# A hybrid decoder layer: the embeddings' product moved from the gate blocks into the second tile's gathers

### What is the reference?

```python
for i in range(DEPTH):
    ...
    h = h + jnp.concatenate([y_conv, y_m], axis=-1) @ w_out[i]
    h = h + peer(rmsnorm(h, norm_ffn_g[i]), peer_wq[i], peer_keys[i], peer_u[i], peer_v[i])
    g = jax.nn.sigmoid(rmsnorm(h, norm_ple_g[i]) @ ple_w_gate[i])
    h = h + g * (p[i] @ ple_w_proj[i])
return rmsnorm(h, norm_final_g)

def block(args):                     # in peer: the experts of 128 tokens
    xt, it, gt = args
    u = u_tab[it]
    a = jnp.einsum('thkd,td->thk', u, xt)
    w = jax.nn.gelu(a, approximate=False) * gt
    return jnp.einsum('thk,thkd->td', w, v_tab[it])
```

### Which lines change?

The projection weights are loaded in four pieces of 512 KB into an unused part of `scores1`, each as soon as the products of the piece before are done. TensorE multiplies each piece for both tiles of tokens between two groups of four slots in the second tile's gathers (eight pieces of work), into PSUM banks 1 to 3. ScalarE copies each result to SBUF, into the space of `raw[0]` and `raw[1]`. As that space is taken, the gate weights of blocks 1 to 3 stream through two `u` buffers in place of `raw[0]` and `raw[1]`. VectorE multiplies the sigmoids with the copy in SBUF in place of PSUM, and the gate blocks hold only the gate products.

```diff
--- before.py
+++ after.py
@@ -62,6 +62,7 @@
 DOTS_AHEAD = 8
 FIRST_PARTS = 5
 BY_BOTH = (0, 3)
+PROJ_GROUP = GROUPS + 13
 PLE_EARLY = {148: 0, 152: 1, 158: 2, 164: 3}
 BY_VECTOR = SLOTS_ALL - 12
 IN_U_RING = range(SLOTS_ALL - 8, SLOTS_ALL - 4)
@@ -146,7 +147,8 @@
         v_rows = [big[:, (G + (i + V_AHEAD) % G) * D + 24:(G + (i + V_AHEAD) % G + 1) * D + 24] for i in range(G)]
         spare = v_rows[V_AHEAD]
         g_rows = u_rows[0]
-        wp = big[:, 2 * D:2 * D + PT * D].rearrange("p (k n) -> p k n", k=PT)
+        late_raw = [u_rows[2 + i].rearrange("p (k n) -> p k n", k=KQ) for i in range(2)] + raw[2:]
+        projected = [raw[t].rearrange("p k n -> p (k n)") for t in range(TT)]
         q_heads = [spare[:, i * 4 * S:(i + 1) * 4 * S].rearrange("p (c t) -> p c t", t=S)
                    for i in range(2)]
         sig = [[spare[:, (2 * b + t) * NB:(2 * b + t + 1) * NB] for t in range(TT)] for b in range(2)]
@@ -155,6 +157,7 @@
         scores1 = sb("scores1", [P, 24, NK])
         ple_rows = scores1[:, 0:D // NK, :].rearrange("p a n -> p (a n)")
         tmp = sb("tmp", [P, 1024])
+        wp_part = scores1[:, D // NK:, :].rearrange("p a n -> p (a n)").rearrange("p (k n) -> p k n", k=PT)
 
         pw = scores0[:, :, :, :].rearrange("p a h s -> p (a h) s")
         diag_e = scores1[:, 0:TT * H, :]
@@ -289,7 +292,8 @@
         diag_ready = sem("diag_ready")
         v_added = sem("v_added")
         peer_out = sem("peer_out")
-        ple_mm = sem("ple_mm")
+        proj_mm = sem("proj_mm")
+        proj_out = sem("proj_out")
         gate_mm = sem("gate_mm")
         sig_out = sem("sig_out")
         ple_used = sem("ple_used")
@@ -337,17 +341,17 @@
             sp.dma_start(p_raw, p.rearrange("(a t) c -> t a c", t=P)).then_inc(small_in[4], 16)
             sp.dma_start(keys_raw, keys.rearrange("a n c -> n a c")).then_inc(small_in[5], 16)
 
-            def load(slot, n, src, quarter, col):
+            def load(slot, n, src, quarter, col, raw=raw):
 
                 sp.wait_ge(lo_ready, n * HALVES + HALVES)
                 sp.sem_inc(passed_s, 1)
                 sp.dma_start(raw[slot], src.rearrange("(k p) n -> p k n", p=P)
                              [:, quarter * KQ:(quarter + 1) * KQ, bass.ds(col, NB)]).then_inc(raw_in[slot], 16)
 
-            def stream(src, at, blocks, block0, order=ORDER_IN):
+            def stream(src, at, blocks, block0, order=ORDER_IN, raw=raw):
                 with sp.Fori(0, blocks) as i:
                     for j, quarter in enumerate(order):
-                        load(j, i * RING + (block0 * RING + j), src, quarter, i * NB + at)
+                        load(j, i * RING + (block0 * RING + j), src, quarter, i * NB + at, raw)
 
             stream(w_in, Q_AT, 8, 0)
             stream(w_in, B_AT, 6, 8)
@@ -360,13 +364,18 @@
             sp.dma_start(ple_rows, g_ple.to_broadcast([P, D])).then_inc(gain_in[2], 16)
             for j in range(2):
                 load(j, PLE0 * RING + j, w_gate, j, 0)
+            sp.wait_ge(chosen, PAIRS)
+            for m in range(BLOCKS_PLE):
+                if m:
+                    sp.wait_ge(proj_mm, m * TT)
+                sp.dma_start(wp_part, w_proj.rearrange("(k p) n -> p k n", p=P)[:, :, m * NB:(m + 1) * NB])\
+                    .then_inc(wp_in, 16)
             sp.wait_ge(v_used, G + TT * SLOTS)
             sp.wait_ge(v_added, SLOTS_ALL - BY_VECTOR)
-            sp.dma_start(wp, w_proj.rearrange("(k p) n -> p k n", p=P)).then_inc(wp_in, 16)
             for j in range(2, RING):
                 load(j, PLE0 * RING + j, w_gate, j, 0)
             sp.dma_start(g_rows, g_final.to_broadcast([P, D])).then_inc(final_in, 16)
-            stream(w_gate, NB, BLOCKS_PLE - 1, PLE0 + 1)
+            stream(w_gate, NB, BLOCKS_PLE - 1, PLE0 + 1, raw=late_raw)
             for t in range(TT):
                 for n, half in enumerate((slice(0, D // 2), slice(D // 2, D))):
                     sp.wait_ge(out_ready, 2 * t + n + 1)
@@ -395,7 +404,7 @@
             pool.iota(iota16[:, :], pattern=[[1, TOPK]], base=0, channel_multiplier=0,
                       allow_small_or_imprecise_dtypes=True).then_inc(consts, 1)
 
-            def make_lo(n, slot, parts=range(HALVES)):
+            def make_lo(n, slot, parts=range(HALVES), raw=raw):
 
                 for part in parts:
                     buffer = (HALVES * slot + part) % SPLIT
@@ -463,7 +472,7 @@
                 make_lo(PLE0 * RING + j, j)
             with pool.Fori(PLE0 + 1, PLE0 + BLOCKS_PLE) as i:
                 for j in range(RING):
-                    make_lo(i * RING + j, j)
+                    make_lo(i * RING + j, j, raw=late_raw)
 
 
         @block.tensor
@@ -737,7 +746,19 @@
                         wait_half(0, PLE0, j)
                         token_half(0, 0, j, j // HALVES)
                         add_rows(1, GROUPS + 8 + j, GROUPS + 9 + j)
-                    add_rows(1, GROUPS + 8 + SPLIT, BY_VECTOR // G)
+                    add_rows(1, GROUPS + 8 + SPLIT, PROJ_GROUP)
+                    for n in range(BLOCKS_PLE * TT):
+                        m, t_of = n // TT, n % TT
+                        if t_of == 0:
+                            pe.wait_ge(wp_in, (m + 1) * 16)
+                        if n >= 3:
+                            pe.wait_ge(proj_out, n - 3 + 1)
+                        for k in range(PT):
+                            last = nc.tensor.matmul(ps[1 + n % 3][:, :], pT[:, k, t_of * P:(t_of + 1) * P],
+                                                    wp_part[:, k, :], start=(k == 0), stop=(k == PT - 1))
+                        last.then_inc(proj_mm, 1)
+                        add_rows(1, PROJ_GROUP + n, PROJ_GROUP + n + 1)
+                    add_rows(1, PROJ_GROUP + BLOCKS_PLE * TT, BY_VECTOR // G)
                     for k in range(BY_VECTOR, SLOTS_ALL):
                         v_landed(pe, k)
                         pe.wait_ge(diag_ready, k + 1)
@@ -751,13 +772,6 @@
             pe.wait_ge(xT_v, 3 * 8)
             for m in range(BLOCKS_PLE):
                 b = m % 2
-                pe.wait_ge(ple_used, 2 * (m + 1))
-                pe.wait_ge(wp_in, 16)
-                for t in range(TT):
-                    for k in range(PT):
-                        last = nc.tensor.matmul(ps[4 + 2 * b + t][:, :], pT[:, k, t * P:(t + 1) * P],
-                                                wp[:, k, m * NB:(m + 1) * NB], start=(k == 0), stop=(k == PT - 1))
-                last.then_inc(ple_mm, 1)
                 pe.wait_ge(sig_out, 2 * (m + 1))
                 if m < BLOCKS_PLE - 1:
                     token_block(b, 0, PLE0 + m, tile0_has=0 if m else SPLIT)
@@ -810,7 +824,7 @@
                                          ps[s][:, :].rearrange("p (k t) -> p k t", k=4), ACT.Copy)\
                         .then_inc(xT_a, 1)
 
-            def make_hi(turn, n, slot, parts=range(HALVES)):
+            def make_hi(turn, n, slot, parts=range(HALVES), raw=raw):
 
                 act.wait_ge(raw_in[slot], turn * 16 + 16)
                 for part in parts:
@@ -818,9 +832,9 @@
                     nc.scalar.activation(w_hi[(HALVES * slot + part) % SPLIT][:, :, :],
                                          raw[slot][:, part * KH:(part + 1) * KH, :], ACT.Copy).then_inc(hi_ready, 1)
 
-            def hi_quarters(first, last):
+            def hi_quarters(first, last, raw=raw):
                 for n in range(first, last):
-                    make_hi(n // RING, n, n % RING)
+                    make_hi(n // RING, n, n % RING, raw=raw)
 
             def hi_blocks(first, last):
                 with act.Fori(first, last) as i:
@@ -976,6 +990,13 @@
                     hi_quarters(PLE0 * RING, PLE0 * RING + 2)
                 if k == SLOTS + 15:
                     transposes_hi(2, range(4))
+                n, more = divmod(k - G * PROJ_GROUP, G)
+                if more == 2 and 0 <= n < BLOCKS_PLE * TT:
+                    if n == 0:
+                        act.wait_ge(lo_ready, HALVES * RING + HALVES * (PLE0 * RING + 2))
+                    act.wait_ge(proj_mm, n + 1)
+                    nc.scalar.activation(projected[n % TT][:, n // TT * NB:(n // TT + 1) * NB],
+                                         ps[1 + n % 3][:, :], ACT.Copy).then_inc(proj_out, 1)
             load_table(ACT.Sqrt)
             sums_squared(1)
             transposes_hi(2, range(4, 8))
@@ -984,14 +1005,16 @@
                 nc.scalar.activation(sig[m % 2][t], ps[2 * (m % 2) + t][:, :], ACT.Sigmoid).then_inc(sig_out, 1)
 
             q0 = PLE0 * RING
-            hi_quarters(q0 + 2, q0 + RING + 2)
+            hi_quarters(q0 + 2, q0 + RING)
+            hi_quarters(q0 + RING, q0 + RING + 2, late_raw)
             for m in range(BLOCKS_PLE - 1):
                 act.wait_ge(half_used, through(PLE0 + m))
                 if m >= 2:
                     act.wait_ge(ple_added, 2 * (m - 1))
                 for t in range(TT):
                     sigmoid(m, t)
```

(12 more changed lines are left out.)

### Where does the old version spend its time?

How to read it: one execution, slowest core, us unless ns; L and a number is a source line. 1 busy time by engine, 2 the same in 40 slices (tenths; PEclk the granted TensorE clock), 3 DMA queues, 4 the chain that set the end, 5 groups by cost and what they waited for, 6 DMA issues and landing times.

```text
span 1970.0 us, 17545 instructions
## 1 busy us (share of the span) xinstructions
PE 1605.8 (82%) x6223; PEld 967.4 (49%) x6223; DVE 973.3 (49%) x1526; ACT 340.1 (17%) x493; POOL 1041.6 (53%) x730
## 2 busy tenths in 40 slices
PE   7999999998997777777777777877887777777798
PEld 6988899877983222222222232332332222222376
DVE  3021320802587666666666566656555555545512
ACT  4334533344430000000000000110000000000144
POOL 4878587785885333443333443446643434333185
PEclk8999999998999999999999999999999999999899
DMA  8555455554489999999999999999999999999852
GB/s 272 174 166 177 132 194 182 169 171 155 171 304 423 421 422 421 422 421 422 421 421 420 419 421 421 421 421 421 420 422 422 421 422 420 421 422 417 321 184 86
DMA packets 133595, 659.05 MB, mean 335 GB/s; under 512 B 12300, under 2 KB 12580, under 8 KB 66980
## 3 DMA queue, kind: packets, MB, share of 16 engines
q0 software_dynamic: 73728, 536.90, 65.7%
q1 hardware_dynamic: 59668, 120.94, 18.1%
q10 hardware_dynamic: 144, 0.52, 0.1%
HBM read 656.23 MB, written 2.10 MB: 334 GB/s over the span
## 4 chain that ended last, share of the span: by engine, by line
DMA 43%; PE 40%; issue 8%; DVE 6%; POOL 2%; ACT 1%; SPq 1%; DVEq 0%; POOLq 0%
DMA big<-in_peer_u,expert 37%; PE ps L721 9%; PE ps L505 5%; PE ps L509 5%; PE ps L507 5%; DMA big<-in_peer_v,expert 5%; PE ps L518 4%; PE ps L522 4%; PE ps L520 4%; DVE big L1354 3%; POOL big L428 1%; PE ps L758 1%; DVE big L1209 0%; DMA big<-in_peer_keys 0%; SPq L335 0%
## 5 line engine op out<-in xcount | busy, mean ns | idle before, releaser
L1354 DVE CUSTOM_DVE_ANT_0 big<-big,xn 128x2048 f32<-128x2048 f32 x256 | 603.2, 2357 | 506.6 <-DMA big<-in_peer_u,expert 503.4
L428 POOL DMA_INDIRECT big<-in_peer_v,expert x256 | 272.9, 1066 | 631.6 <-PE ps L721 602.8
L721 PE MATMUL ps<-big,mix_consts 128*128 128x512 f32 x976 | 459.2, 616 | 151.7 <-DVE mix_consts L1365 67.7
L721 PEld LDWEIGHTS ps<-big,mix_consts 128*128 128x128 f32 x976 | 180.0, 194 | 428.2 <-issue 198.7
L412 POOL DMA_INDIRECT big<-in_peer_u,expert x256 | 277.0, 1082 | 89.7 <-issue 85.9
L403 POOL TENSOR_TENSOR w_lo<-big,w_hi 128x1024 fp32r<-128x1024 f32 x100 | 240.9, 2415 | 124.8 <-ACT w_hi L818 124.7
L721 PE MATMUL ps<-big,ones 128*128 128x512 f32 x488 | 227.1, 609 | 77.8 <-DVE mix_consts L1365 68.8
L721 PE MATMUL ps<-big,mask 128*128 128x512 f32 x488 | 227.1, 609 | 76.6 <-DVE ones L1365 64.3
L403 POOL TENSOR_TENSOR w_lo<-raw,w_hi 128x1024 fp32r<-128x1024 f32 x104 | 249.1, 2404 | 64.9 <-ACT w_hi L818 64.8
L505 PE MATMUL ps<-xT_hi,w_lo 128*128 128x256 f32 x896 | 256.1, 286 | 4.4 <-DVE xT_lo L1040 2.7
L509 PE MATMUL ps<-xT_hi,w_hi 128*128 128x256 f32 x896 | 255.3, 285 | 0.0
(11 more groups left out here) (198 smaller groups left out, 1064.3 us busy)
## 6 DMA issues: line engine op xcount, KB each, us to landing
raw<-in_w_in SPq DMA_DIRECT2D x28, 1024.0 KB, 5.0
big<-in_w_in SPq DMA_DIRECT2D x28, 1024.0 KB, 5.1
raw<-in_w_out SPq DMA_DIRECT2D x8, 1024.0 KB, 5.0
big<-in_w_out SPq DMA_DIRECT2D x8, 1024.0 KB, 5.0
raw<-in_peer_wq SPq DMA_DIRECT2D x8, 1024.0 KB, 5.1
big<-in_peer_wq SPq DMA_DIRECT2D x8, 1024.0 KB, 5.1
raw<-in_ple_w_gate SPq DMA_DIRECT2D x8, 1024.0 KB, 9.1
big<-in_ple_w_gate SPq DMA_DIRECT2D x8, 1024.0 KB, 5.3
```

The lines of the kernel that those rows point to most:

```text
L428: pool.indirect_dma_start(out=v_row(k), out_offset=None, in_=v_tab[:, :], in_offset=bass.IndirectOffsetOnAxis(ap=expert[:, k:k + 1], axis= ...
L721: last_mm = nc.tensor.matmul(ps[4 * t + n][:, :], v_diag[s], v_rows[s][:, n * NB:(n + 1) * NB], start=False, stop=True, skip_group_check=True)
L1354: v.tensor_tensor_reduce(out=u_rows[k % G], in0=u_rows[k % G], in1=xn[:, k // SLOTS, :], scale=1.0, scalar=0.0, op0=ALU.mult, op1=ALU.add, ...
```

### How fast was the old version?

| what | before |
| --- | --- |
| median of the runs | 1972.16 us (1971.16 to 1972.19) |
| the profiled execution, its span | 1972.09 us, 1970.0 us |
| TensorE busy (share of the span) | 1605.8 us (82%) |
| VectorE, ScalarE, GpSimd busy | 973.3, 340.1, 1041.6 us |
| DMA, mean over the span | 335 GB/s; 420 to 423 GB/s in the gathers |
| chain that ended last | DMA 43%, PE 40%, issue 8%, DVE 6% |
| the last gathered row lands | at 1851.07 us |
| the transposes of the second tile | begin at 1858.54 us |
| the gate blocks | from 1863.63 to 1960.78 us |
| granted TensorE clock, 1851.0 to 1868.7 us | 0.71 |
| granted TensorE clock, 1885.1 to 1960.8 us | 1.00 |

### What was predicted before the run?

TensorE was taken to bound the kernel from the first product after the gathers to the last sigmoid, and full DMA engines the gathers. The sum was 1972.2 - 13.7 + 5.0 = 1963.5 us, range 1960.5 to 1967.0.

### Did it help?

Run time stayed within half a per cent, down by 0.40%.

The changed kernel takes 1963.02 us (median, 1961.23 to 1963.74; the kernel before beside it 1970.91 us). The ratio is 0.9960, 95% interval 0.9948 to 0.9973, so it is faster by 0.27% to 0.52%. The profiled execution took 1963.74 us with a span of 1962.0 us, 8.0 us less than before.

A forecast was written before the change was run, and what follows sets the result against it.

The forecast's parts named there:

- The gain of 13.7 us: Gate blocks: taking out all four blocks' embedding products saves 4 x 3.43 = 13.7 us, as TensorE sets the pace.
- The cost of 5.0 us: Second tile's gathers, DMA engines full: 2.1 MB of projection weights at 420 GB/s add 5.0 us.
- The moved products cost nothing: Second tile's gathers: eight products of about 1.7 us cost nothing, as 1.91 us of transposes left the usual 4.99 us step.
- The strongest case for the other side: Gathers: waits pass through TensorE's adds, so eight 1.7 us pieces lengthen them one to one, 1977.2 us; chance of slower 0.04.
- the slow clock ahead of the gate blocks: First gate block: its 5.13 us product ran at clock 0.71; gate products inherit the slow stretch, so only 3.43 us counts.
- by a small margin: Gate blocks: TensorE still sets the pace, a block lasting 21.8 us against GpSimd's 19.1 us busy.
- the smaller miss that the prediction named: Gate blocks: GpSimd's splits come late, giving back part of the 13.7 us.

### Why was the prediction right?

The forecast was 1963.5 us, a sum of two terms; the changed kernel took 1963.02 us (ratio 0.9960, interval 0.9948 to 0.9973). That it came within 0.5 us is in part luck: the sum started from 1972.2 us, while the six runs of the kernel before have a median of 1970.91 us, and the cost came out 0.5 us higher. As a difference, 8.7 us were forecast and 7.9 us measured. The main cause: in the four gate blocks TensorE has almost no idle time, so the 4 x 3.43 us of embedding products that left them came off the end almost in full (97.15 us of gate blocks before, 83.65 us after, -13.5 us), and the gathers, which were given both the loads and the products, were charged for the loads alone (+5.5 us at the landing of the last row).

- The gain of 13.7 us, the products' own time on TensorE: it was 13.5 us in the trace. With only half of each product left out of the kernel before, and nothing moved, a block fell from 25.2 to 23.5 us, the 1.72 us of half a product, and the kernel took 1963.13 us against 1969.3 us (ratio 0.9967, interval 0.9958 to 0.9977). So the gain needs neither the move of the 2 MB load nor the new buffers of the gate weights.
- The cost of 5.0 us, 2.1 MB at 420 GB/s: the four loads show in the trace as late steps between dot products, 5.5 us in all. Sixteen such loads added alone to the kernel before cost 21.6 us in the gathers where they ran, 1.35 us each against 1.25 us by the gathers' rate; the kernel took 1994.67 us (ratio 1.0122, interval 1.0101 to 1.0144). The size was right to a tenth; whether the last 0.1 us per load is due to the shorter rows (2 KB, where a gathered row has 8 KB) was not tried, nor was another size of load, so that the price goes by bytes is argued from this agreement.
- The moved products cost nothing: the step between dot products stayed at 4.98 us across those that no load stood beside, and with each product computed twice it stayed there too (599.7 us from the dot product of slot 136, of 256, to the last one, against 600.4 us with the products once; ratio 0.9975, interval 0.9966 to 0.9985). The strongest case for the other side, that TensorE's adds are in the chain of the gathers and what stands between them is paid, asked for 13.7 us more there and is refuted. The chain of waits does pass through TensorE's adds, but a `u` gather takes 16.5 us from issue to landing in the full queue, and that leaves room: with the products doubled one was issued 1.8 us late, landed 14.7 us after its issue, and its dot product started on time.
- That the slow clock ahead of the gate blocks would move on to the next work held in this trace. Before, the first block's product ran at a granted clock of 0.55 (1863.6 to 1866.9 us; the 0.71 of the prediction is the mean of a stretch with both levels), after 12.6 us in which TensorE was busy for 5.66 us. After the change the first gate products ran at 0.50, the lower level of 1.2 GHz, from 1869.1 to 1872.0 us, and then at 2.4 GHz. Counting 3.43 us and not 5.13 us for the first block was right there. It differs between executions, though: with the products doubled the gate blocks ran at 1.00 from their first product at 1870.4 us and took 82.3 us in place of 83.65 us, and with half of each product left out they ran at 1.00 from the start as well, while TensorE had been busy for as little of the time ahead (5.66 of 12.5 us and 5.59 of 12.6 us). This moves the end by 1.4 us; what decides it stays open.
- That GpSimd would keep pace with TensorE "by a small margin" was wrong in size, and nearly in outcome. GpSimd's part of a block was taken as the 19.1 us of before, against a block of 21.8 us. It became 21.3 to 21.7 us, so almost nothing of the margin was left, and the chain of waits now runs through its splits. TensorE was still busy for 21.70 of 21.70 us in the second block; in the last one it waited once for GpSimd's last split, at 1945.63 us, for some 0.3 us. So the smaller miss that the prediction named, splits that come late, did begin to show.

Why GpSimd took longer is in the groups of the gate blocks (engine, shapes, count, then busy us and mean ns; L403 and L412 are its splits). Before:

```profile
L403 POOL TENSOR_TENSOR w_lo<-big,w_hi 128x1024 fp32r<-128x1024 f32 x16 | 38.3, 2404 | 47.5 <-ACT w_hi L818 47.5
...
L1463 DVE TENSOR_TENSOR h<-h,big 128x512 f32<-128x512 f32 x6 | 3.9, 698 | 0.1
L1459 DVE TENSOR_TENSOR big<-ps,big 128x512 f32<-128x512 f32 x6 | 3.9, 686 | 70.0 <-ACT big L984 70.0
```

After:

```profile
L412 POOL TENSOR_TENSOR w_lo<-big,w_hi 128x1024 fp32r<-128x1024 f32 x28 | 70.7, 2558 | 32.7 <-ACT w_hi L832 32.7
...
L1487 DVE TENSOR_TENSOR h<-h,big 128x512 f32<-128x512 f32 x6 | 16.8, 2834 | 0.1
L1482 DVE TENSOR_TENSOR big<-raw,big 128x512 f32<-128x512 f32 x6 | 10.3, 1760 | 44.7 <-ACT big L1005 44.7
```

The same addition to `h` takes 2834 ns in place of 698, the multiplication 1760 ns in place of 686, and GpSimd's split 2558 ns in place of 2404. Before, the addition had two inputs in SBUF as well, but it ran almost wholly while GpSimd waited for TensorE to finish a product. After, GpSimd has no such pause, and the multiplication has both inputs in SBUF too. The timeline shows what happens when they meet. Before, a multiplication with one input in PSUM, during a split; then, after, a multiplication and an addition with both inputs in SBUF:

```profile
1887.85 2.40 POOL L403 TENSOR_TENSOR w_lo<-raw,w_hi 128x1024 fp32r<-128x1024 f32 x1
1888.72 0.69 DVE L1459 TENSOR_TENSOR big<-ps,big 128x512 f32<-128x512 f32 x1 [25.14 <-ACT big L984]
```

```profile
1892.16 2.84 POOL L412 TENSOR_TENSOR w_lo<-big,w_hi 128x1024 fp32r<-128x1024 f32 x1
1892.67 2.89 DVE L1482 TENSOR_TENSOR big<-raw,big 128x512 f32<-128x512 f32 x1
1894.97 2.85 POOL L412 TENSOR_TENSOR w_lo<-big,w_hi 128x1024 fp32r<-128x1024 f32 x1
1895.59 2.78 DVE L1487 TENSOR_TENSOR h<-h,big 128x512 f32<-128x512 f32 x1
```

With an input in PSUM the operation took its usual 0.69 us in the middle of a split. With both in SBUF, eleven of the twelve operations of the first three blocks began during a split, and each ended 0.55 us after that split did (1892.67 + 2.89 = 1895.56 us, the split at 1892.16 + 2.84 = 1895.00 us); the twelfth began while no split ran and took 0.68 us. GpSimd pays as well: most splits that follow such an operation take 2.84 to 2.87 us in place of 2.40. The Trainium skill says in "SBUF — State Buffer", sections "Who interferes with whom" and "SBUF: two separate sides", that a VectorE instruction with two SBUF inputs contends with a GpSimd instruction that reads SBUF, and that whichever starts first keeps the shared port pair until it ends. The trace agrees: the excess of an addition, 2834 - 698 = 2.1 us, is less than one split of GpSimd (2.4 us). Whether leaving the products in PSUM would have kept the multiplications out of this was not tried.

### To carry to other kernels

Before work is moved from a stretch where one engine is full into another, each of its parts is priced by what fills the new place: here the matrix products were free in the gathers and their 2 MB of weights cost 1.4 us per 512 KB piece. A step once absorbed, such as 1.9 us of transposes between two slots, was good evidence here that more of the kind would be, as TensorE had idle time in each group of slots. And a busy time read from before may rest on pauses that the change removes: engines that hardly overlapped start to collide.

### What was not expected of the hardware?

With the 3.43 us product gone from a block, GpSimd no longer paused when VectorE's four operations of the block came, and the multiplications now read both inputs from SBUF. Together this made the four operations four times as long (from 2.6 us to 9.7 and 10.5 us). VectorE has room for that here; the kernel lost some 0.3 us by GpSimd's share of it at most.

A load from SyncE's queue into full DMA engines landed sooner after its issue than the gathers around it: 10.3 us for a 512 KB piece, where a 1 MB `u` gather took 16.5 us (both medians); the gathers paid for it. The Trainium skill's "DMA: Bandwidth & Descriptors", section "SWDGE vs HWDGE vs iDMA", says that each DMA engine takes turns between its internal queues, which the two kinds feed separately; these landings agree with that. It is no rule that such a load is the sooner one: before the change, two 1 MB loads issued one behind the other (and behind a third) on the same queue at 1069.45 us in the gathers took 20.5 and 31.9 us.
